# Router weights loaded during the ninth head, another order for the last three pairs' weights, and an unpermuted activation

**Profile.** The page is one execution under the profiler, slowest core; times in us unless marked ns, Lnnn a source line. Parts: engine busy times, 40 slices in busy tenths (PEclk is TensorE's granted clock), DMA queues, the critical chain, the costliest instruction groups (busy, mean ns, idle before and its releaser), DMA issues.

```text
span 1150.7 us, 12335 instructions
## 1 busy us (share of the span) xinstructions
PE 1044.6 (91%) x4977; PEld 448.9 (39%) x4977; DVE 240.2 (21%) x472; ACT 120.8 (10%) x290; POOL 8.9 (1%) x21
## 2 busy tenths in 40 slices
PE   4999986799999998989999898999999989999996
PEld 3856553434344342423333332434242424242432
DVE  2265632411211111111111111111111111111113
ACT  1013332000000000000000000000000000000001
POOL 0000000000000000000000000000000000000000
PEclk9999988799999999999999999999998999999999
DMA  8656107199999999999999999999999999999981
GB/s 266 253 237 275 73 1 296 60 430 427 428 428 428 428 428 428 428 429 428 428 428 428 428 428 429 428 429 428 428 429 429 428 428 428 428 429 428 428 357 55
DMA packets 35345, 423.64 MB, mean 368 GB/s; under 512 B 5812, under 2 KB 5828, under 8 KB 10660
## 3 DMA queue, kind: packets, MB, share of 16 engines
q1 hardware_dynamic: 32756, 422.07, 87.1%
q10 hardware_dynamic: 2576, 1.40, 0.6%
HBM read 422.41 MB, written 1.05 MB: 368 GB/s over the span
## 4 chain that ended last, share of the span: by engine, by line
PE 56%; DMA 34%; DVE 6%; ACT 2%; issue 1%; ACTq 1%; POOL 0%; SPq 0%; POOLq 0%; DVEq 0%
DMA dn_ring<-in_w_down_dram 33%; PE psum L703 20%; PE psum L718 16%; PE psum L522 5%; PE psum L663 5%; PE psum L498 2%; PE psum L601 2%; PE psum L528 2%; DVE shared L1034 2%; DMA shared<-in_router_w_dram 2%; DVE shared L1030 1%; DVE shared L1032 1%; PE psum L556 1%; ACT shared L396 0%; DVE shared L852 0%
## 5 line engine op out<-in xcount | busy, mean ns | idle before, releaser
L703 PE MATMUL psum<-gu_ring,shared 128*64 128x512 f32 x2048 | 445.7, 593 | 0.0
L718 PE MATMUL psum<-dn_ring,shared 128*64 128x512 f32 x1024 | 244.7, 628 | 40.0 <-DMA dn_ring<-in_w_down_dram 38.9
L703 PEld LDWEIGHTS psum<-gu_ring,shared 128*64 128x64 f32 x2048 | 144.1, 137 | 281.1 <-issue 278.3
L718 PEld LDWEIGHTS psum<-dn_ring,shared 128*64 128x64 f32 x1024 | 72.9, 143 | 193.2 <-issue 129.0
L1030 DVE TENSOR_SCALAR shared<-psum 128x512 f32<-128x512 f32 x32 | 22.1, 692 | 403.3 <-PE psum L703 403.3
L973 DVE TENSOR_TENSOR shared<-posm,iota 128x256 f32<-128x256 f32 x50 | 21.3, 426 | 298.9 <-PE psum L498 298.4
L681 PE MATMUL psum<-shared 64*128 64x512 f32 x272 | 67.6, 615 | 0.1
L663 PE MATMUL psum<-shared,hmix 128*128 128x128 f32 x544 | 66.1, 282 | 1.1 <-DVE shared L973 1.1
L498 PE MATMUL psum<-ident,shared 128*128 128x128 f32 (+1 forms) x243 | 44.6, 293 | 23.3 <-DVE shared L1034 12.9
L474 ACT ACTIVATE shared<-psum 128x512 f32<-128x512 f32 x32 | 19.1, 597 | 439.6 <-PE psum L703 439.6
L663 PEld LDWEIGHTS psum<-shared,hmix 128*128 128x128 f32 x544 | 64.5, 198 | 1.2 <-DVE shared L973 1.2
(11 more groups left out here) (142 smaller groups left out, 354.7 us busy)
## 6 DMA issues: line engine op xcount, KB each, us to landing
gu_ring<-in_w_gate_up_dram SPq DMA_DIRECT2D x128, 2048.0 KB, 27.5
dn_ring<-in_w_down_dram SPq DMA_DIRECT2D x64, 2048.0 KB, 25.0
gu_ring<-in_w_in_dram SPq DMA_DIRECT2D x12, 1024.0 KB, 20.2
dn_ring<-in_w_out_dram SPq DMA_DIRECT2D x4, 1024.0 KB, 8.1
xres<-in_x_dram SPq DMA_DIRECT2D x2, 512.0 KB, 5.3
out_dram<-hmix SPq DMA_DIRECT2D x2, 512.0 KB, 2.6
dn_ring<-in_b_gate_up_dram ACTq DMA_DIRECT2D x3, 256.0 KB, 11.9
gu_ring<-in_final_norm_w_dram SPq DMA_DIRECT2D x1, 512.0 KB, 3.7
```

The lines of the kernel that those rows point to most:

```text
L703: last = mm(bank[2 + b][CAP * c:CAP * (c + 1), :], xg[:, k, CAP * half:CAP * (half + 1)], gu_ring[:, 8 * half + k, w0:w0 + 512], start=Fal ...
L718: last = mm(bank[4][CAP * c:CAP * (c + 1), :], actT[:, a0:a0 + CAP], dn_ring[:, k // 2, w0:w0 + 512], start=False, stop=(k == KT - 1), ski ...
```

**Timings so far.**

- median of 3 runs: 1146.89 us (1144.39 to 1150.66)
- profiled execution, its own time: 1152.44 us
- its span: 1150.7 us
- TensorE busy: 1044.6 us, 91%
- VectorE busy: 240.2 us, 21%
- ScalarE busy: 120.8 us, 10%
- HBM read: 422.41 MB
- mean granted TensorE clock: 0.967
- L1034, the activation's last step on VectorE: 32 times, mean 1100 ns
- L736, the four turns of one activation (in the last expert, from 1126.66 us): 0.66 us together

**Reference program.**

```python
def moe_ffn(h, router_w, router_b, w_gate_up, b_gate_up, w_down, b_down):
    logits = (xf @ router_w + router_b).astype(jnp.float32)      # 1024 x 32
    top_v, top_i = lax.top_k(logits, TOP_K)
    gates = jax.nn.softmax(top_v, axis=-1)
    ...
    def expert_block(args):
        tok, g, e = args
        xb = x_pad[tok]
        gu = xb @ w_gate_up[e] + b_gate_up[e]                    # 1024 x 2048 for each expert
        gate, up = gu[:, :D_FF], gu[:, D_FF:]
        gate = jnp.minimum(gate, SWIGLU_LIMIT)
        up = jnp.clip(up, -SWIGLU_LIMIT, SWIGLU_LIMIT)
        act = (up + 1.0) * (gate * jax.nn.sigmoid(SWIGLU_ALPHA * gate))
        return (act @ w_down[e] + b_down[e]) * g[:, None]        # 1024 x 1024 for each expert
```

**Modification.** It does three things. The router's weights and the second copy of the ffn norm's weights are loaded by ScalarE's queue in the ninth head (g = 8) instead of after the last; they lie where the distance table of the first eight heads lay, and the two constant matrices of the slot count move to the place next to it. The loop of loads ends two pairs earlier, and the loads of the last three pairs are issued in another order: expert by expert, gate-up and then down; in between, the down weights of the pair before go between the halves of the first gate-up. And the activation is written as it is computed, while the four turns read it with a stride of four elements.

```diff
+LAST = 4
...
-        rw = part(5120, 256).rearrange("p (k e) -> p k e", k=KT)
-        tri = part(4736, P)
-        ones = part(4736 + P, P)
+        rw = part(4736, 256).rearrange("p (k e) -> p k e", k=KT)
+        tri = part(5120, P)
+        ones = part(5120 + P, P)
...
-            with sp.Fori(0, more * PAIRS + (PAIRS - 2)) as j:
+            with sp.Fori(0, more * PAIRS + (PAIRS - LAST)) as j:
                 e = ((j + 1) % PAIRS) * 2
                 load_gu_half(j, e, 0)
                 load_dn_second(j, (j % PAIRS) * 2 + 1)
                 load_gu_half(j, e, 1)
                 load_dn_first(j, e)
-            j = more * PAIRS + (PAIRS - 2)
-            load_gu_half(j, NE - 2, 0)
-            load_dn_second(j, NE - 3)
-            load_gu_half(j, NE - 2, 1, (0, 1))
-            load_dn_first(j, NE - 2)
-            load_gu_half(j, NE - 2, 1, (2, 3))
-            load_dn_second(more * PAIRS + (PAIRS - 1), NE - 1)
+            for i in range(PAIRS - LAST, PAIRS - 1):
+                j = more * PAIRS + i
+                e = 2 * i + 2
+                if i == PAIRS - LAST:
+                    load_gu_half(j, e, 0, (0, 1))
+                    load_dn_second(j, e - 1)
+                    load_gu_half(j, e, 0, (2, 3))
+                else:
+                    load_gu_half(j, e, 0)
+                load_dn_first(j, e)
+                load_gu_half(j, e, 1)
+                load_dn_second(j + 1, e + 1)
...
-            act.dma_start(rw, router_w.rearrange("o (k p) e -> p (o k) e", p=P)).then_inc(rw_in, 16)
-            act.dma_start(ffn_p[:, :].rearrange("p (q j) -> p q j", j=2),
-                          ffn_norm_w.rearrange("o (q p j) -> p (o q) j", p=P, j=2)).then_inc(ffn_in, 16)
+                if g == NH:
+                    act.wait_ge(scores_read, NH)
+                    act.dma_start(rw, router_w.rearrange("o (k p) e -> p (o k) e", p=P)).then_inc(rw_in, 16)
+                    act.dma_start(ffn_p[:, :].rearrange("p (q j) -> p q j", j=2),
+                                  ffn_norm_w.rearrange("o (q p j) -> p (o q) j", p=P, j=2)).then_inc(ffn_in, 16)
...
-                    last = turn(bank[7][:, P * c:P * (c + 1)], act_t[:, P * c:P * (c + 1)])
+                    last = turn(bank[7][:, P * c:P * (c + 1)], act_t.rearrange("n (p k) -> n k p", k=4)[:, c, :])
...
-                V.scalar_tensor_tensor(out=act_t.rearrange("n (k p) -> n p k", k=4),
-                                       in0=sig_t.rearrange("n (p k) -> n p k", k=4), scalar=st[:, 61:62],
-                                       in1=up_t.rearrange("n (p k) -> n p k", k=4), op0=ALU.min,
+                V.scalar_tensor_tensor(out=act_t, in0=sig_t, scalar=st[:, 61:62], in1=up_t, op0=ALU.min,
                                        op1=ALU.mult).then_inc(act_ready, 1)
```

**Outcome.** New time over old: 0.9879, so faster.

The changed kernel takes 1135.19 us (median of 6 runs, 1133.47 to 1137.12); in the same rounds the kernel before takes 1148.78 us (6 runs, 1144.07 to 1155.83). The ratio is 0.9879, 95% interval 0.9846 to 0.9913, so between 0.9% and 1.5% faster. The profiled execution took 1136.29 us, its span is 1134.6 us, 16.1 us less than the span of before.

What follows compares the result with a forecast made beforehand. The prediction took the weight stream to bound the experts, so its restart behind the router and TensorE's work after its end count. Router 6.0, end 10.5 and activation 0.4 sum to 17 us: 1130 us, 8 in 10 between 1124 and 1137.

Steps and rivals of the forecast that it cites:

- The router: Ahead of the experts: TensorE's 7.80 us wait for router weights goes, saving about 6.5 us; everything behind moves up.
- ScalarE's last copy: At the router: with its weights present, TensorE waits for this copy instead, over at 194.4 us.
- the two issues: On ScalarE: the two moved load issues, about 1 us, now fall among the heads and may cost 0.5 us.
- The bound of the pairs: Experts, from 230 us on: the weight stream bounds them, DMA share 1.01 at 429 GB/s; savings inside a pair count nothing.
- 0.4 us, for the last expert alone: Activation: VectorE's last step may fall from 1.10 to 0.7 us; only the last expert's lies on the path, 0.4 us.
- The end: Last experts: down weights in order of use let TensorE get ahead; last down at 1127.2 instead of 1137.9, 10.5 us saved.
- one gap of 1.3 us where few loads are queued: Last six experts' layout: the weight stream has this single gap and is over at about 1119.5 us.
- Order and activation together: End and activation terms of the sum: 10.5 us for the loads' order and 0.4 us for the last expert's activation.
- 7.0 us for each down: Last six experts' layout: TensorE's own duration per down, beside 13.9 us per gate-up and 4 or 7 between.
- The sum: Whole kernel: 6.0 + 10.5 + 0.4 = 17 us saved, so 1130 us.

Runs made afterwards that it cites:

- the change, gap in the stream filled: Whole change, with expert 27's first gate-up load issued ahead of expert 26's down weights instead of behind them; 1133.39 us, ratio 0.9855 to the kernel before.

**Why the prediction was right, and where its sizes were off.**

The forecast was 1130 us, between 1124 and 1137, and 94 in 100 for a kernel faster by over half a per cent. Measured were 1135.19 us against 1148.78, ratio 0.9879. The kernel is faster for the two reasons that were named, an earlier start of the experts and an earlier catch-up at their end; both were shown one at a time. The gain was smaller than forecast, 13.6 us instead of 17. This table is read from the traces, one execution each, in us:

| | first gate-up starts | last down ends | between | median of the runs |
|---|---|---|---|---|
| before | 220.5 | 1137.9 | 917.4 | 1148.8; 1151.0 in the rounds of the experiments |
| router weights early, alone | 212.4 | 1129.6 | 917.2 | 1144.5 (before: 1151.0) |
| activation, alone | 212.4 | 1129.2 | 916.8 | 1151.1 (before: 1151.0) |
| order of loads, alone | 220.7 | 1129.3 | 908.7 | 1142.7 (before: 1151.0) |
| the change | 212.3 | 1121.8 | 909.6 | 1135.2 (before: 1148.8) |
| the change, gap in the stream filled | 214.0 | 1120.3 | 906.3 | 1133.4 (before: 1151.0) |

- The router. The prediction said that TensorE waits 7.80 us for the router's weights, that 6.5 of them are saved, and that all behind moves up, the restart of the weight stream included. In the traces the wait fell from 7.80 to 0.94 us, so 6.9 us; with this part alone the kernel took 1144.5 us against 1151.0. That the wait was on the path was right. What TensorE would wait for then was not: the prediction named ScalarE's last copy, over at 194.4 us, which by its own times would have saved 6.2 us and not the 6.5 it wrote; in fact the matmul starts behind the first of VectorE's copies, while ScalarE's still run (192.33 us, against 193.0). That the two issues would cost 0.5 us among the heads was wrong, but small: ScalarE's next step starts 0.8 us late, at 141.17 us, while TensorE works on the output projection until 144.8 and waits for nothing.
- What the prediction didn't see: the wait isn't the same in every execution. The same late load landed 18.0 us after its issue in one trace and 13.1 us in another, where it cost 0.5 us instead of 6.9. Of 20 runs of the kernel before, 5 took 1146.4 to 1147.9 us and 15 took 1150.3 to 1152.9; no kernel with the early load shows two such groups. So an early load spares most executions a wait that some hardly have. The page "DMA: Bandwidth & Descriptors" of the Trainium skill, section "Queues, rings and completion order", says that each DMA engine takes turns between the queues at the level of packets. In the quicker of the two traces the 128 KB had landed at 192.0 us, while the large loads still moved bytes until 196, which agrees; in the other the last 0.15 MB moved after 199 us and the small load landed at 200.5, so there it came last. Which packets were served when, no run here shows.
- The bound of the pairs. The prediction held that the stream bounds the experts and that nothing saved inside a pair counts. The activation alone shows it: VectorE's step fell from 1100 to 752 ns in all 32 experts, and the kernel took 1151.1 us against 1151.0, ratio 1.0006 (0.9987 to 1.0025). That holds for the old order. In the new one TensorE waits for no weights between the down of expert 24 and the last gate-up, so each step of a pair counts there: from the down of expert 25 to that of 27 TensorE took 53.5 us in the whole change and 54.0 with the order alone, 1.5 us over the last three pairs. The whole change gave this back in the last gate-up, which took 17.3 us against 15.8, as the stream was late. The prediction's 0.4 us, for the last expert alone, left this out; what the activation is worth with the gap filled, no run shows.
- The end. The prediction said that TensorE was held by expert 29's down weights, which queued behind the next gate-up, until 1080 us, and had the stream's lead to work off; in order of use it would end its last down 7.7 us behind the stream instead of 19.8. It is 7.4 us. (By its own times, 1137.9 and 1127.2, the saving would have been 10.7 us and not the 10.5 it wrote.) With the order alone the kernel took 1142.7 us against 1151.0.
- The step that failed is a size: "one gap of 1.3 us where few loads are queued". The gap is 4.1 us. Order and activation together were put at 10.9 us and gave 7.8 (917.4 less 909.6), and with the gap filled they gave 11.1. Expert 25's down weights now land earlier, but TensorE reaches them no earlier than 950.96 us, behind its gate-up and gather. So the slot for the next down weights comes free at 954.66, while the queue, with two gate-up loads behind them instead of four, runs dry at about 952.4, and the full rate is back only at 958. Of the 4.1 us some 2.3 passed before the next load was issued, and 1.7 were lost while the stream restarted. A part of the delay is TensorE's clock. The prediction laid TensorE out with 7.0 us for each down, but that of expert 24 took 9.83 us: behind a wait of 2.55 us the granted clock was 0.50 until about 926 us. With the order alone the same down ran at 1.00, ended 1.1 us earlier counted from the first gate-up, and the gap was 3.3 us. So even at the full clock the gap was over twice the forecast; how the 1.3 us were worked out, the prediction doesn't say.
- The base. The sum was taken from 1146.89 us, the median of three runs; six runs gave 1148.78 and twenty on another occasion 1151.01. With 2.8 us for the gap and 1.9 us for the base the forecast comes to 1134.7 us, and with the 0.9 us more that the router's wait gave (6.9 instead of 6.0) to 1133.8. That the first of these lies so near the measured 1135.2 is in part luck, as the medians of the kernel before differ by more than that between rounds.

The main cause of the measured 13.6 us, then: the wait for the router's weights (6.9 us in the traces) and TensorE's catch-up at the end (8.7 us for the order alone, 7.8 in the whole change). In the whole change the two make 6.9 + 7.8 = 14.7 us by the traces; the trace of before is one with the long wait, and three of the six runs behind the median of before took under 1147 us. The whole change gains less at the end than the order alone, 0.9 us less in one trace each: its down of expert 24 ended 1.1 us later behind the half clock, and what the activation gained it waited for again.

**What to carry to other kernels.**

Where a stream of weights bounds a loop, look at three places first: when the stream starts, where it has gaps, and how much work is left behind its last byte. A small load that something waits for is better put where no large loads are under way, even if the other queue looks free; here that took it from 13 or 18 us to 2.2. When the order of loads in a ring is changed so that the consumer gets ahead, write down for each load how long its slot is still in use and how many microseconds of loads are still queued ahead of it: where the queued loads end first, the stream has a gap, and the restart costs more on top (1.7 us here). Lay the consumer out at the granted clock that its rows show behind a wait, and not at the full one.

**What the runs showed of the hardware.**

- A load of 128 KB in pieces of 128 bytes took 2.2 us to land with no large load under way, and 13.1 or 18.0 us beside three loads of 2 MB issued from another queue.
- With the activation read at a stride of four float32 elements, TensorE's weight load in a turn took 204 ns at the median instead of 141 and its matmul 285 instead of 273 ns, so four turns of an expert took 0.75 us instead of 0.66. VectorE's write of the same 128 by 512 elements took 752 ns in order and 1100 ns when each four neighbours went to four places 128 elements apart.
- When the queue had run dry, the stream needed until 958 us to be at its full rate again, 3.3 us after the issue of the next load at 954.66: 98 GB/s from 954 to 956 and 254 GB/s from 956 to 958, while a single load of 2 MB was queued (the second was issued at 958.1).
- Behind a wait of 2.55 us TensorE's granted clock was 0.50, its lower level, from 920 to about 926 us, though TensorE was busy from 920.3 on; 32 matmuls took 9.83 us instead of 7.09. In the kernel with the order alone the same 32 matmuls stood behind waits of 2.0 and 1.2 us and ran at 1.00.
